# Slab 13 of each expert loop gets a place of its own, and a second loop turn is written out

### What does this kernel compute?

```python
# xr: the sorted rows of one expert; D_MODEL 1024, D_EXPERT 512, N_EXPERTS 32
y = (silu(xr @ w_gate[e]) * (xr @ w_up[e])) @ w_down[e]
...
out = jnp.zeros((T, D), jnp.float32).at[row_tok].add(y * row_w[:, None])
```

### What was edited?

A third slab of each loop, index 13, moves out of the ring: its first half lies over `XN`, its second half in `arena` from 6144, where `diag` and `sel` were. It is issued in its old turn, behind slab 12, once the sorting and the spreading of the slots are done. All later slabs move up by one place of the ring. Two turns of the loop are written out at the start in place of one, since the slab's address differs from those that the loop computes. GpSimd's tables, which are written to the same room in the second layer, wait for slab 13 in place of slab 6.

```diff
-AHEAD = (MOE0 + 5, MOE0 + 6, MOE1 + 5, MOE1 + 6)
-SPLIT = (MOE0 + 6, MOE1 + 6)
-AHEAD_BYTES = 16 * 3
+AHEAD = (MOE0 + 5, MOE0 + 6, MOE0 + 13, MOE1 + 5, MOE1 + 6, MOE1 + 13)
+SPLIT = (MOE0 + 6, MOE0 + 13, MOE1 + 6, MOE1 + 13)
+AHEAD_BYTES = 16 * 5
+PEELED = 2
@@ def expert_steps
-    for b in range(BODY):
-        step((0, b), False)
-    with eng.Fori(1, turns - 1) as i:
+    for t in range(PEELED):
+        for b in range(BODY):
+            step((t, b), False)
+    with eng.Fori(PEELED, turns - 1) as i:
@@ places
-        split = [[X[:, :, :].rearrange("p t d -> p (t d)"), ar(at, half_slab)] for at in (17984, 12288)]
+        X_flat, XN_flat = (v[:, :, :].rearrange("p t d -> p (t d)") for v in (X, XN))
+        split = [[X_flat, ar(17984, half_slab)], [XN_flat, ar(6144, half_slab)],
+                 [X_flat, ar(12288, half_slab)], [XN_flat, ar(6144, half_slab)]]
@@ SyncE
-                    for i, dst in enumerate(split[layer]):
+                    for i, dst in enumerate(split[2 * layer]):
                         sp.dma_start(dst, src[:, i * half_slab:(i + 1) * half_slab]).then_inc(s["ahead_loaded"], 16)
+                def load_over_sorting():
+                    sp.wait_ge(s["slots_spread"], layer + 1)
+                    sp.wait_ge(s["sorted_mm"], KD * (layer + 1))
+                    m, e = expert_slab(2 * RING + 1)
+                    for i, dst in enumerate(split[2 * layer + 1]):
+                        sp.dma_start(dst, down[e][:, i]).then_inc(s["ahead_loaded"], 16)
...
-                for j in range(first + 2, 3 * RING):
-                    placed(j)
+                for j in range(first + 2, 4 * RING):
+                    if j == 2 * RING + 1:
+                        load_over_sorting()
+                    else:
+                        placed(j)
                 turns = EXPERT_SLABS // RING
-                with sp.Fori(3, turns - 1) as i:
+                with sp.Fori(4, turns - 1) as i:
                     for k in range(RING):
                         sp.wait_ge(s["slabs_done"], i * RING + (n0 + k - RING + 1))
                         m, e = expert_slab(RING + k)
-                        one(n0 + 2 * RING + k, m, i * BODY + (e - BODY), loaded(n0 + 2 * RING + k))
+                        one(n0 + 3 * RING + k, m, i * BODY + (e - BODY), loaded(n0 + 3 * RING + k))
@@ TensorE
                 if n in AHEAD:
-                    pe.wait_ge(s["ahead_loaded"], AHEAD_BYTES * (1 + (n > MOE1)))
+                    layer = int(n > MOE1)
+                    whole = n in (MOE0 + 13, MOE1 + 13)
+                    pe.wait_ge(s["ahead_loaded"], AHEAD_BYTES * layer + (AHEAD_BYTES if whole else 16 * 3))
...
                     if u == 1:
                         pe.wait_ge(s["xkv_out"], (2, 10)[q])
+                        pe.wait_ge(s["ahead_loaded"], AHEAD_BYTES * layer + 16 * 3)
                         sort(1, (2, 3))
...
-                            pe.wait_ge(loaded(n + RING), e[0] * 16 + (slab_bytes_due(n + RING) - 16))
+                            m = n + PEELED * RING
+                            pe.wait_ge(loaded(m), e[0] * 16 + (slab_bytes_due(m) - 16 * PEELED))
@@ GpSimd, s5_tables
-                pool.wait_ge(s["slabs_done"], SPLIT[1] + 1)
+                pool.wait_ge(s["slabs_done"], SPLIT[3] + 1)
```

More of the change, by code:

```diff
@@ L893, in view @@
                     def view(e, plus):
-                        turn = e[0] if isinstance(e[0], int) else 1
+                        turn = e[0] if isinstance(e[0], int) else PEELED
                         n = n0 + turn * RING + e[1] * PER_EXPERT + plus
```

### What did one profiled run look like?

How to read it: one execution, slowest core, us unless ns; L and a number is a source line. 1 busy time by engine, 2 the same in 40 slices (tenths; PEclk the granted TensorE clock), 3 DMA queues, 4 the chain that set the end, 5 groups by cost and what they waited for, 6 DMA issues and landing times.

```text
span 1723.6 us, 22297 instructions
## 1 busy us (share of the span) xinstructions
PE 1618.9 (94%) x9137; PEld 1012.0 (59%) x9137; DVE 451.2 (26%) x971; ACT 235.7 (14%) x521; POOL 97.4 (6%) x165
## 2 busy tenths in 40 slices
PE   8999988888899999999988888889999998999998
PEld 7755444444446657655444444448477777688843
DVE  4311111111113323222111111124976212244411
ACT  4110000000002121101000000022123013100000
POOL 2200000000000000193000000010000000000000
PEclk9999999999999999999999999999999999999999
DMA  9989999999998543899999999997243441454400
GB/s 332 421 361 425 426 428 426 426 426 425 426 419 279 188 171 124 351 415 427 427 426 426 426 426 424 427 379 278 74 147 111 182 146 49 140 162 150 147 25 25
DMA packets 107909, 512.42 MB, mean 297 GB/s; under 512 B 17002, under 2 KB 46283, under 8 KB 74059
## 3 DMA queue, kind: packets, MB, share of 16 engines
q1 hardware_dynamic: 105563, 506.24, 73.1%
q10 hardware_dynamic: 2288, 5.40, 0.8%
HBM read 506.38 MB, written 5.24 MB: 297 GB/s over the span
## 4 chain that ended last, share of the span: by engine, by line
PE 60%; DMA 34%; DVE 5%; ACT 1%; issue 1%; SPq 0%; DVEq 0%; ACTq 0%
DMA ring<-in_w_up 33%; PE PS L923 13%; PE PS L1416 9%; PE PS L1182 4%; PE PS L1426 4%; PE PS L965 4%; PE PS L1193 2%; PE PS L952 2%; PE PS L868 2%; PE PS L1357 2%; PE PS L1346 2%; PE PS L1369 2%; PE PS L1163 2%; PE PS L780 2%; PE PS L765 1%; DMA ring<-in_x_wkv 1%
## 5 line engine op out<-in xcount | busy, mean ns | idle before, releaser
L923 PE MATMUL PS<-ring,arena 128*64 128x256 f32 x3968 | 450.3, 381 | 62.8 <-DMA ring<-in_w_up 49.5
L923 PEld LDWEIGHTS PS<-ring,arena 128*64 128x64 f32 x3968 | 287.7, 137 | 246.4 <-DMA ring<-in_w_up 68.6
L965 PE MATMUL PS<-ring,arena 128*64 128x512 f32 x1024 | 233.9, 598 | 1.2 <-ACT arena L1593 1.2
L2050 DVE TENSOR_TENSOR arena<-PS,arena 128x256 f32<-128x256 f32 x64 | 27.2, 425 | 726.1 <-ACT arena L1585 726.1
L965 PEld LDWEIGHTS PS<-ring,arena 128*64 128x64 f32 x1024 | 68.3, 136 | 157.8 <-issue 157.8
L1416 PE MATMUL PS<-hT,ring 128*128 128x256 f32 x704 | 152.1, 379 | 0.0
L1416 PEld LDWEIGHTS PS<-hT,ring 128*128 128x128 f32 x704 | 133.7, 190 | 18.1
L952 PE MATMUL PS<-arena,hT 64*128 64x512 f32 x512 | 127.2, 615 | 1.9 <-ACT arena L1602 1.9
L1182 PE MATMUL PS<-hT,ring 128*128 128x256 f32 x448 | 99.9, 384 | 0.0
L1593 ACT ACTIVATE arena<-PS 128x256 f32<-128x256 f32 x64 | 24.6, 384 | 517.4 <-PE PS L939 517.4
L1182 PEld LDWEIGHTS PS<-hT,ring 128*128 128x128 f32 x448 | 85.7, 193 | 12.8 <-issue 1.1
(11 more groups left out here) (401 smaller groups left out, 1381.6 us busy)
## 6 DMA issues: line engine op xcount, KB each, us to landing
ring<-in_w_down SPq DMA_DIRECT2D x64, 2048.0 KB, 24.6
ring<-in_w_gate SPq DMA_DIRECT2D x62, 2048.0 KB, 25.4
ring<-in_w_up SPq DMA_DIRECT2D x62, 2048.0 KB, 25.6
ring<-in_f_w_up SPq DMA_DIRECT2D x22, 1024.0 KB, 7.1
ring<-in_w_in SPq DMA_DIRECT2D x9, 2048.0 KB, 13.3
ring<-in_f_w_down SPq DMA_DIRECT2D x5, 2048.0 KB, 8.0
arena<-in_w_gate SPq DMA_DIRECT2D x2, 2048.0 KB, 23.5
ring<-in_x_wkv SPq DMA_DIRECT2D x2, 2048.0 KB, 8.2
```

Of the source, the lines that this page charges most:

```text
L923: mm = pe.matmul(PS[half * WINDOW:(half + 1) * WINDOW, bank, m * half_f:(m + 1) * half_f], xw[bank][:, k, :], mat(k, F_EXP)[:, half * half ...
L965: mm = pe.matmul(PS[half * WINDOW:(half + 1) * WINDOW, 3, :], hidT[:, w, k * WINDOW:(k + 1) * WINDOW], mat(k, D)[:, half * 512:(half + 1) ...
```

### How long did it take before?

| what | value |
|---|---|
| median of 3 runs | 1729.59 us (1725.82 to 1730.6) |
| profiled execution's own time | 1725.45 us |
| its span | 1723.6 us |
| TensorE (PE) busy | 1618.9 us, 94% of the span |
| weight loads of TensorE (PEld) busy | 1012.0 us, 59% |
| VectorE (DVE) / ScalarE (ACT) / GpSimd (POOL) busy | 451.2 / 235.7 / 97.4 us |
| DMA, the queue of the slabs | 506.24 MB, 73.1% of 16 engines' span |
| mean rate read from memory over the span | 297 GB/s |

### What was expected?

The DMA stream was taken to bound each expert loop's end, so only holes ahead of it could be saved: 1729.6 - 2 x 4.92 = 1719.8 us, range 1714 to 1725.5 us.

### What happened to the run time?

New time over old: 0.9951, so close to no change.

| kernel | median | runs | ratio to the kernel before, 95% interval |
|---|---|---|---|
| before | 1727.56 us (1725.32 to 1730.6) | 5 | |
| with the change | 1719.09 us (1715.79 to 1722.07) | 5 | 0.9951 [0.9931, 0.997] |

The change gains 8.47 us, 0.49%; the interval reaches from 5 to 12 us. The profiled execution took 1722.07 us with a span of 1720.3 us. It is the slowest of the five, and that of before is one of its fastest, so the two spans differ by only 3.3 us. The stages have to be compared one by one.

The account below looks back on a forecast made before the run.

Parts of the forecast that it names:

- The loop's end is the end of the stream: Both expert loops: DMA sets the pace late (layer 0 from 184 us), streaming 426 GB/s; only holes ahead can be saved.
- One hole in each loop, and the early slab fills it: At 94-101 and 726-733 us DMA idles 5.6 and 6.1 us; slab 13, issued right behind slab 12, fills it.
- 4.92 us in each loop, 9.8 us in all: Both expert loops: each ends one slab's transfer earlier, 29.51 us / 6 = 4.92 us, 9.8 us together.
- one slab ahead from there and stays so: Load stream of each loop, once slab 14 takes the issue at 100.36 us: keeps a lead of 4.92 us.
- The two loops add up: Both expert loops: the forecast subtracts 2 x 4.92 us from 1729.6 us, 9.8 us in all.
- What lies behind a loop moves along whole: Stages behind each expert loop: they start when the loop ends and keep its whole gain of 4.92 us.
- Written-out turns cost nothing: Start of each loop: no cost, as a written-out step takes 12.84 us, the same as the loop's.
- the strongest way to slower: Both loops: fetching longer code holds TensorE up, places come free 8 us later, about 1736 us; slower by over 0.3%: 0.05.
- The later tables cost nothing: GpSimd's tables: they start later, but still while TensorE sets the pace; no time was put on them.

Follow-up runs that it names:

- second comparison: The change once more, unaltered, against the kernel before run beside it (24 runs, median 1728.22 us): 1720.36 us, ratio 0.9957 [0.9943, 0.997].

### Why was the prediction right, and by how much it missed?

The main cause of the gain is that slab 13 of each expert loop, which has a place of its own now, is issued 12 us earlier, into a hole of the stream of loads: the loops became 4.85 and 4.67 us shorter. The prediction was 1719.8 us, 9.8 us under its start of 1729.6 us. Measured were 1719.09 us, 8.47 us under the kernel before, and 7.9 us in a second comparison. The way it came about is the one that was forecast. That the time was missed by only 0.7 us is in part luck: the start, a median of three runs, lay 2.0 us above the median of five, 1727.56 us, and the gain was forecast 1.3 us too large, so that the two errors partly cancel. Each step:

**The loop's end is the end of the stream: right, but TensorE's wait was misread.** The prediction said that TensorE sets the pace at first and the DMA from 184 us on, and that only holes in the stream ahead of that count. It took from the chain of waits that TensorE waits 25.76 us and works 3.70 us in each turn. That 25.76 us is one load's time from issue to landing (25.6 us on the page before), while TensorE works on other slabs: from 184 to 503 us of the kernel before it was busy for 288.29 of 319 us, so it waits about 2.8 us in a turn of 29.51 us. That the DMA sets the pace there holds all the same. In the kernel after, the stretch in which the DMA limits shows a full stream in both layers (us, busy us of TensorE, its weight loads, VectorE, ScalarE and GpSimd, granted clock, DMA share, GB/s):

```profile
210.15:498.25 288.10, 261.35 (x1768) 132.05 (x1768) 38.75 (x80) 25.10 (x60) 0.00 (x0) 1.00 1.01 426
838.87:1127.27 288.40, 261.34 (x1768) 131.97 (x1768) 38.75 (x80) 25.10 (x60) 0.00 (x0) 1.00 1.01 426
```

The stream moves 426 GB/s at a DMA share of 1.01, and TensorE is idle for 27 us of 288, at full clock: its work is not what limits here. By the Trainium skill (Perfetto Trace Analysis, Roofline) a single core is bounded by its 16 DMA engines at about 435 GB/s; the trace agrees, with 426 GB/s over 288 us.

**One hole in each loop, and the early slab fills it: right, and the main cause.** In the kernel before, slab 13 waited for its place of the ring from 87.5 to 100.4 us, and from about 96 us on the stream had run empty. In fine stretches of before (the same columns):

```profile
94.00:96.00 2.00, 2.00 (x12) 1.00 (x10) 0.42 (x1) 0.66 (x2) 0.00 (x0) 1.00 0.64 270
96.00:100.00 4.00, 4.00 (x20) 1.20 (x18) 1.51 (x3) 0.00 (x0) 0.00 (x0) 1.00 0.03 12
100.00:102.00 2.00, 2.00 (x20) 1.27 (x18) 0.00 (x0) 0.60 (x1) 0.00 (x0) 1.00 0.35 49
102.00:104.00 2.00, 2.00 (x22) 1.32 (x20) 0.00 (x0) 0.00 (x0) 0.00 (x0) 1.00 0.89 332
```

and of the kernel after:

```profile
94.00:96.00 2.00, 2.00 (x14) 1.02 (x12) 0.32 (x1) 0.66 (x2) 0.00 (x0) 1.00 0.97 410
96.00:100.00 4.00, 4.00 (x22) 1.25 (x20) 1.62 (x4) 0.00 (x0) 0.00 (x0) 1.00 0.95 395
100.00:102.00 2.00, 2.00 (x20) 1.16 (x17) 0.00 (x0) 0.60 (x1) 0.00 (x0) 1.00 0.65 188
102.00:104.00 2.00, 2.00 (x22) 1.34 (x20) 0.00 (x0) 0.00 (x0) 0.00 (x0) 1.00 0.80 299
...
138.00:144.00 6.00, 6.00 (x55) 3.70 (x53) 0.00 (x0) 0.60 (x1) 0.00 (x0) 1.00 0.96 367
```

Rate times length, summed from 94 to 104 us, is 1.35 MB before and 3.37 MB after; a full stream would have moved 4.26 MB. At 426 GB/s the hole was 6.8 us long and is 2.1 us now: 4.7 us are filled, nearly one slab (4.92 us). That the filling is the whole gain, to within the noise, was shown by taking it away: with all of the change in place, but slab 13 held back until slab 7, which held its ring place before, is used up, the kernel took 1726.90 us, ratio 0.9997 [0.9988, 1.0006].

**4.92 us in each loop, 9.8 us in all: right in kind, a little too large.** The prediction took each loop's gain to be a whole slab, "one slab ahead from there and stays so". From its first matrix product to its last group, the loop of layer 0 became 4.85 us and that of layer 1 4.67 us shorter in the first profile of the change, 4.49 and 5.25 us in the second; with the slab held back in layer 1 alone, layer 0 gained 4.25 us. The five average 4.7 us. The lead doesn't stay whole: the next place in the way came free, and its slab was issued, only at 139.03 us, and between 138 and 144 us the stream moved 367 GB/s, a new hole of 6 x (426 - 367) / 426 = 0.8 us. From 136 to 150 us it moved 404 GB/s in this profile, 418 in the second, and 425 in the kernel before. To the last load that TensorE waits for behind the first loop 4.36 us are left. So the stream gave back 4.36 + 4.67 = 9.0 us in the first profile and, read in the same way, 4.44 + 5.25 = 9.7 us in the second, for the 9.8 us forecast. The rates can't be read closer than some tenths of a microsecond: by them alone 4.7 - 0.8 = 3.9 us of the 4.36 would be left.

**The two loops add up: right.** With slab 13 held back in the second layer alone, the kernel took 1724.50 us, ratio 0.9978 [0.9967, 0.9989], about half of the gain.

**What lies behind a loop moves along whole: right for the work, not for the clock.** In the first profile of the kernel after, attention took 47.67 us for 46.31 (granted clock 0.96 for 1.00), and two stages of the second block 74.57 for 72.91 us (0.93 for 0.98) and 32.06 for 30.37 us (0.95 for 1.00). These 4.7 us are the larger part of why its span is only 3.3 us under that of before. In a second profile of the same kernel the first of those two stages had 72.89 us at 0.98 again. The scatter of the kernel before goes with the granted clock, averaged over a run, too: of 24 runs, its six at 0.994 took 1725.75 to 1727.47 us, its ten at 0.991 1729.1 to 1730.03 us. The ten runs of the change, each set against the mean of before at its own clock, are 8 to 11 us faster, 8.9 us on average (0.990 and 0.992 have one run of before each). That is close to the 9.0 and 9.7 us of the stream. Whether the change itself makes a dip in attention likelier stays open: from the first product behind the layer-0 loop's loads to attention's output projection two profiles of the change took 106.4 and 107.6 us, one of before and three of altered kernels 105.0 us; the median differences, 8.5 and 7.9 us, leave room for 0.5 to 1.8 us of it.

**Written-out turns cost nothing: right.** The kernel before with two turns written out, and nothing else, took 1726.96 us, ratio 0.9995 [0.9985, 1.0004]. So fetching the longer code, the strongest way to slower, didn't hold TensorE up. The 8 us in each loop that the prediction put on it stood on no row, and nothing of it showed.

**The later tables cost nothing: right.** GpSimd builds them from 755 to 821 us in place of 726 to 792 us, still while TensorE sets the pace (up to 839 us in layer 1). With the place, the written-out turns and the late tables all present but slab 13 held back, the time was that of before, 1726.90 us.

### What carries over to other kernels?

Where a stream of loads limits the end of a loop, look for holes in the stream ahead of that part, in stretches of a few microseconds: a share of 0.20 for 7 us was worth about 0.25% of the whole kernel, although the page's slice of 43 us showed 361 GB/s and the DMA as 80 to 90% busy. A place that is used only once, for one early load, was enough to gain nearly that load's time here; whether one more place of the ring for the whole loop would gain more was not run. Forecast the gain as the smaller of the hole and the load (here 6.8 and 4.92 us, for 4.25 to 5.25 us gained), and take something off, since a stream that is ahead can meet the next place that isn't free. And read from the busy times, not from the chain of waits, how long an engine is idle.

### What did the runs show of the hardware that was not expected?

A hole costs more than the wait for its release: in the kernel before slab 13 was issued at 100.36 us, no data moved up to 101 us (0 GB/s from 100 to 101 us), and between 102 and 104 us the rate was 332 GB/s still. This fits with the kernel after: there the rate was 395 GB/s from 96 to 100 us and slab 14 was issued at 100.50 us, and still 2.1 us of the hole are left.

Some operations of VectorE took twice as long or more while GpSimd built its tables. The same operation on 128 x 512 elements, in the kernel before, with GpSimd idle (108 to 158 us) and then busy (740 to 790 us; line, engine, operation, count, busy us and mean ns):

```profile
L2062 DVE SCALAR_TENSOR_TENSOR hT<-hT,arena 128x512 f32<-128x512 f32 x4 | 3.0, 746 | 0.0
```

```profile
L2062 DVE SCALAR_TENSOR_TENSOR hT<-hT,arena 128x512 f32<-128x512 f32 x4 | 6.1, 1525 | 0.0
```

It took 1525 ns in place of 746 ns. A copy within SBUF, the memory of the tiles, took 1022 ns for 427 ns, while an operation with one of its two inputs in PSUM, where TensorE's results lie, took 426 ns in both stretches. By the Trainium skill (SBUF — State Buffer, SBUF: two separate sides) the two engines share a pair of ports that one instruction holds alone, and the other blocks; the trace agrees in direction, with a factor of 2.0 here. It cost no time in that stretch, since TensorE was busy without a gap from 740 to 816 us.
